# Transposed softmax values, per-tile decay sums and a one-pass meta tile in a hybrid attention block

## The diff under test

The value product of the softmax part works on probabilities divided by their denominator; the values are the stationary operand and the result comes out transposed, once per tile instead of once per round. The chunks of 64 frames and the meta tokens are separate operands. Log decays are summed and multiplied per tile of 256 columns. The meta tokens stand three times in the edge tile, and masks in `valid` pick their high and low parts, so that one pass over 128 rows adds all three products. The orders of the engines' instructions change as well (those of TensorE are shown). New buffers, semaphores and the moved weight rows are left out.

```diff
+            if i == PRE:
+                hi, lo = x_slot(x_hi, i), x_slot(x_lo, i)
+                nc.vector.tensor_scalar(lo, hi.bitcast(F32), vld[:, V_HI_X:V_HI_X + 1], None, ALU.mult).then_inc(x_mix, 1)
+                dve.wait_ge(x_mix, 1)
+                nc.vector.scalar_tensor_tensor(out=lo, in0=x_in[:, (EDGE + 1 + i) % 2, :], scalar=vld[:, V_LO_X:V_LO_X + 1],
+                                               in1=lo.bitcast(F32), op0=ALU.mult, op1=ALU.add).then_inc(x_lo_ready, 1)
+                return
...
+        def decay_sum(pe, i):
+
+            if i % 2 == 0:
+                pe.wait_ge(la_lo_ready, i // 2 + 1)
+            if i == 0:
                 pe.wait_ge(own_exp, 1)
                 pe.wait_ge(carry_set, 1)
-            for i, la in enumerate((la_hi, la_lo)):
-                nc.tensor.matmul(bank[:, B_DECAY, :], later, la[:], start=g == 0 and i == 0, stop=False,
-                                 skip_group_check=True)
-            for la in (la_hi, la_lo):
-                ins = nc.tensor.matmul(bank[:, B_DECAY, Bq], ones, la[:, A], start=False, stop=True,
+            if i % 2:
+                tile_rest(pe, i - 1)
+            for n, la in enumerate((la_hi, la_lo)):
+                ins = nc.tensor.matmul(bank[:, B_DECAY, A], later, la[:, half_of(i)], start=i == 0 and n == 0, stop=n == 1,
                                        skip_group_check=True)
             ins.then_inc(decay_ready, 1)
 
-        def decay_exp(act, g):
-            cols = slice(0, GK if g == GROUPS else 2 * GK)
-            act.wait_ge(decay_ready, g + 1)
-            if g == GROUPS:
-                act.wait_ge(kdec_ready, g)
-            nc.scalar.activation(gb[:, cols], bank[:, B_DECAY, cols], ACT.Exp).then_inc(dec_out, 1)
-
-        def decay_carry(pe, g):
-
-            pe.wait_ge(dec_out, g + 1)
+        def tile_rest(pe, i):
+
+            pe.wait_ge(dec_out, i + 1)
             for la in (la_hi, la_lo):
-                nc.tensor.matmul(bank[:, B_DECAY, :], rest, la[:], start=False, stop=False, skip_group_check=True)
-            for la in (la_hi, la_lo):
-                ins = nc.tensor.matmul(bank[:, B_DECAY, A], ones, la[:, Bq], start=False, stop=True,
+                ins = nc.tensor.matmul(bank[:, B_DECAY, A], rest, la[:, half_of(i)], start=False, stop=False,
                                        skip_group_check=True)
-            ins.then_inc(carried, 1)
+            if i % 2:
+                ins.then_inc(carried, 1)
 
         def edge_decay(pe):
 
             pe.wait_ge(edge_la, 1)
-            nc.tensor.matmul(bank[:, B_DECAY, A], tri, la_edge[:], start=False, stop=True,
+            nc.tensor.matmul(bank[:, B_DECAY, A], cst[:, C_EDGE:C_EDGE + P], la_edge[:], start=False, stop=True,
                              skip_group_check=True).then_inc(decay_ready, 1)
...
+        def decay_exp(act, i):
+            act.wait_ge(decay_ready, i + 1)
+            if i == PRE:
+                act.wait_ge(kdec_ready, PRE)
+            nc.scalar.activation(gb[:, half_of(i)], bank[:, B_DECAY, A], ACT.Exp).then_inc(dec_out, 1)
+
+        def tile_keys(i):
+            return gk_own[:, EDGE, :] if i == PRE else kk[:, (i // 2) % 2, half_of(i)]
+
+        def key_decay(dve, i):
+            dve.wait_ge(dec_out, i + 1)
+            nc.vector.tensor_tensor(tile_keys(i), tile_keys(i), gb[:, half_of(i)], ALU.mult).then_inc(kdec_ready, 1)
+
+        def key_hi(act, i):
+            act.wait_ge(kdec_ready, i + 1)
+            if i > 1:
+                act.wait_ge(sum_done, i - 1)
+            nc.scalar.activation(kd_hi[:, half_of(i)], tile_keys(i), ACT.Copy).then_inc(kd_hi_ready, 1)
+
+        def key_lo(dve, i):
+            c = half_of(i)
+            dve.wait_ge(kd_hi_ready, i + 1)
+            if i == PRE:
+                dve.wait_ge(sum_done, PRE)
+                nc.vector.tensor_scalar(kd_lo[:, c], kd_hi[:, c].bitcast(F32), vld[:, V_HI:V_HI + 1], None,
+                                        ALU.mult).then_inc(edge_mix, 1)
+                dve.wait_ge(edge_mix, 1)
+                nc.vector.scalar_tensor_tensor(out=kd_lo[:, c], in0=tile_keys(i), scalar=vld[:, V_LO:V_LO + 1],
+                                               in1=kd_lo[:, c].bitcast(F32), op0=ALU.mult, op1=ALU.add).then_inc(kd_lo_ready, 1)
+                return
+            nc.vector.tensor_tensor(kd_lo[:, c], tile_keys(i), kd_hi[:, c].bitcast(F32), ALU.subtract).then_inc(kd_lo_ready, 1)
 
...
         def prefix_sum(pe, i, pairs=(0, 1)):
 
-            pe.wait_ge(kd_lo_ready, i // 2 + 1)
+            pe.wait_ge(kd_lo_ready, i + 1)
             pe.wait_ge(x_lo_ready, i + 1)
             if i == 0 and 0 in pairs:
-                pe.wait_ge(swa_out, 4)
                 pe.wait_ge(exp_done, 4)
-                pe.wait_ge(pt_prev_out, 4)
+            if i == 0 and 1 in pairs:
+                pe.wait_ge(swa_out, OWN)
+                pe.wait_ge(pt_out, 4)
             for p in pairs:
                 c = slice((i % 2) * GK + p * P, (i % 2) * GK + (p + 1) * P)
                 for half in range(2):
                     h = slice(half * HALF, (half + 1) * HALF)
-                    ins = three_pass(bank[:, B_SUM + 2 * p + half, :], kd_hi[:, c], kd_lo[:, c], x_slot(x_hi, i)[:, h],
-                                     x_slot(x_lo, i)[:, h], i == 0, i == PRE)
+                    o = bank[:, B_SUM + 2 * p + half, :]
+                    if i == PRE:
+                        ins = nc.tensor.matmul(o, kd_lo[:, c], x_slot(x_lo, i)[:, h], start=False, stop=True)
+                    else:
+                        ins = three_pass(o, kd_hi[:, c], kd_lo[:, c], x_slot(x_hi, i)[:, h], x_slot(x_lo, i)[:, h],
+                                         i == 0, False)
             if 1 in pairs:
                 ins.then_inc(sum_done, 1)
...
+        def normalise(dve, s):
+            r = s % 2
             dve.wait_ge(exp_done, s + 1)
             nc.vector.tensor_tensor(denom[:, r, :], rowsum[:, r, :], esink[:, r, :], ALU.add).then_inc(denom_ready, 1)
             dve.wait_ge(denom_ready, 2 * s + 1)
             nc.vector.reciprocal(rden[:, r, :], denom[:, r, :]).then_inc(denom_ready, 1)
             dve.wait_ge(denom_ready, 2 * s + 2)
             if s == 0:
+                dve.wait_ge(zeros_set, 2)
+            else:
+                dve.wait_ge(pt_ready, s)
+            nc.vector.tensor_tensor(pn[:].rearrange("p h (a n) -> p h a n", a=2),
+                                    probs[:].rearrange("p h (a n) -> p h a n", a=2)[:, :, :, 0:CH],
+                                    rden[:, r, :].unsqueeze(2).unsqueeze(3).to_broadcast([P, 4, 2, CH]), ALU.mult)
+            nc.vector.tensor_tensor(pm[:].rearrange("p (j g) m -> p g j m", g=2)[:, :, :, 0:META],
+                                    probs[:, :, CH:PREV].rearrange("p (g j) m -> p g j m", g=2),
+                                    rden[:, r, :].rearrange("p (g j) -> p g j", g=2).unsqueeze(3).to_broadcast([P, 2, 2, META]),
+                                    ALU.mult).then_inc(pn_ready, 1)
+
+        def prob_transposes(pe, s):
+            pe.wait_ge(pn_ready, s + 1)
+            if s == 0:
+                pe.wait_ge(q_sb_out, 2)
+            else:
+                pe.wait_ge(pt_out, s)
+                if s % 2 == 0:
+                    pe.wait_ge(swa_out, s // 2)
+            for i in range(4):
+                nc.tensor.transpose(bank[:, B_PT, i * P:(i + 1) * P], pn[:, i, :], ident)
+            nc.tensor.transpose(bank[:, B_PTMETA, 0:P], pm[:].rearrange("p h m -> p (h m)"), ident).then_inc(pt_ready, 1)
+
+        def probs_out(act, s):
+            act.wait_ge(pt_ready, s + 1)
+            if s == 2:
+                act.wait_ge(pv_ready, 1)
+            nc.scalar.activation(pt[:].rearrange("p (g s n) -> p g s n", g=2, s=2)[:, :, s % 2, :],
+                                 bank[:, B_PT, :].rearrange("p (g n) -> p g n", g=2), ACT.Copy)
+            nc.scalar.activation(pt_meta[:, s % 2, :], bank[:, B_PTMETA, 0:P], ACT.Copy).then_inc(pt_out, 1)
+
+        def weighted_values(pe, t):
+            pe.wait_ge(pt_out, 2 * t + 2)
+            if t == 0:
+                pe.wait_ge(values_out, 1)
+            for j in range(2):
+                nc.tensor.matmul(bank[:, B_PT, :].rearrange("p (s j q) -> p s j q", s=2, j=2)[:, :, j, :], v_meta[:, j, :],
+                                 pt_meta[:], start=j == 0, stop=False, skip_group_check=True)
+            for i in range(2):
+                q = slice(i * CH, (i + 1) * CH)
+                for g in range(2):
+                    r = slice(g * DH, (g + 1) * DH)
+                    v = kvg_tok[:, t * HALF + P + g * DH:t * HALF + P + (g + 1) * DH] if i else v_even[:, t, r]
+                    p = pt[:, g * HALF:(g + 1) * HALF].rearrange("p (h q) -> p h q", q=P)[:, :, q]
+                    ins = nc.tensor.matmul(bank[r, B_PT, :].rearrange("p (h q) -> p h q", q=P)[:, :, q], v, p, start=False, stop=True,
+                                           skip_group_check=True)
```

(216 more changed lines are left out.)

89 lines of the change are left out of this document (34 added, 55 removed).

## The program it belongs to

```python
# softmax attention, per chunk c: keys = meta chunk, chunk c-1, chunk c
s = einsum('bnqhgd,bnkhd->bnhgqk', qb, keys) * scale      # masked
m = maximum(max(s, -1), sink); p = exp(s - m)
p = p / (sum(p, -1) + exp(sink - m))
o = einsum('bnhgqk,bnkhd->bnqhgd', p, vals)
# GLA, per chunk of 64
cum = cumsum(log_a, axis=2); total = cum[:, :, -1]
kdec = kc * exp(total[:, :, None] - cum)
U = einsum('bncht,bnchv->bnhtv', kdec, vc)                # S = exp(total) * S + U
o = einsum('bncht,bnhtv->bnchv', qc, S_all)
mix = concatenate([swa_out, rms_norm(gla_o) * silu(gg)]) @ w_out
h = h + mix; h = h + (silu(hn2 @ w_gate) * (hn2 @ w_up)) @ w_down
out = rms_norm(h, final_norm_w)
```

## The kernel as it stood

| | |
|---|---|
| median of 3 executions | 420.55 us (420.44 to 436.84) |
| profiled execution, slowest core | span 415.9 us (all cores 412.0 to 415.9) |
| TensorE busy | 401.9 us (97%), 2301 matmul records |
| VectorE busy | 253.8 us (61%), 372 instructions |
| ScalarE busy | 223.0 us (54%), 351 instructions |
| share of the chain of waits | PE 90%, DMA 3%, DVE 1%, ACT 1% |
| matmuls of `three_pass` in the chain (L333, L334, L335) | 27%, 26%, 26% |
| memory traffic | 69.77 MB, mean 168 GB/s |

### One profiled run, no edit

How to read it: one execution, slowest core, us unless ns; L and a number is a source line. 1 busy time by engine, 2 the same in 40 slices (tenths; PEclk the granted TensorE clock), 3 DMA queues, 4 the chain that set the end, 5 groups by cost and what they waited for, 6 DMA issues and landing times.

```text
span 415.9 us, 5985 instructions; the slowest of 8 cores (412.0 to 415.9 us)
## 1 busy us (share of the span) xinstructions
PE 401.9 (97%) x2301; PEld 340.7 (82%) x2301; DVE 253.8 (61%) x372; ACT 223.0 (54%) x351; POOL 25.2 (6%) x48
## 2 busy tenths in 40 slices
PE   5989999999999999999999999999999999999993
PEld 2869989888998888889888888888888888889982
DVE  2674986666888765566868755455436445545515
ACT  3665777468678744755546645444444444434304
POOL 0000210000231200020200000000000000000001
PEclk9999999989999999999999999999999999999997
DMA  7979440734655265324642665555556555563002
GB/s 181 294 235 309 163 145 11 294 112 147 206 170 188 102 225 180 114 89 149 204 155 102 249 208 186 193 192 188 196 171 207 185 190 182 184 202 102 2 0 101
DMA packets 21770, 69.77 MB, mean 168 GB/s; under 512 B 2800, under 2 KB 4080, under 8 KB 21744
## 3 DMA queue, kind: packets, MB, share of 16 engines
q1 hardware_dynamic: 21024, 68.35, 49.5%
q10 hardware_dynamic: 720, 1.05, 1.2%
HBM read 68.35 MB, written 1.05 MB: 167 GB/s over the span
## 4 chain that ended last, share of the span: by engine, by line
PE 90%; DMA 3%; SPq 2%; issue 2%; DVE 1%; ACT 1%; POOLq 0%; POOL 0%; ACTq 0%; DVEq 0%
PE bank L333 27%; PE bank L334 26%; PE bank L335 26%; DMA stage<-in_w 3%; PE bank L1200 1%; PE bank L813 1%; PE bank L811 1%; PE bank L656 1%; SPq L446 1%; PE bank L674 1%; SPq L318 1%; PE bank L743 1%; PE bank L578 1%; PE bank L557 1%; PE bank L1147 0%
## 5 line engine op out<-in xcount | busy, mean ns | idle before, releaser
L310 DVE TENSOR_TENSOR w_lo<-stage,w_hi 128x1024 fp32r<-128x1024 f32 x48 | 58.8, 1224 | 49.0 <-ACT w_hi L301 48.6
L301 ACT ACTIVATE w_hi<-stage 128x1024 fp32r<-128x1024 f32 x48 | 51.0, 1062 | 62.4 <-PE bank L335 62.3
L333 PE MATMUL bank<-w_hi,xo_lo 128*128 128x512 f32 (+1 forms) x192 | 71.5, 372 | 4.9 <-DVE w_lo L328 3.0
L335 PE MATMUL bank<-w_hi,xo_hi 128*128 128x512 f32 (+1 forms) x192 | 70.6, 368 | 0.0
L334 PE MATMUL bank<-w_lo,xo_hi 128*128 128x512 f32 (+1 forms) x192 | 70.5, 367 | 0.0
L310 DVE TENSOR_TENSOR wkg_lo<-stage,wkg_hi 128x1024 fp32r<-128x1024 f32 x26 | 32.7, 1258 | 30.3 <-ACT wkg_hi L301 30.1
L333 PEld LDWEIGHTS bank<-w_hi,xo_lo 128*128 128x128 f32 x192 | 36.2, 188 | 12.2 <-DVE w_lo L328 4.1
L301 ACT ACTIVATE wkg_hi<-stage 128x1024 fp32r<-128x1024 f32 x26 | 27.6, 1060 | 26.9 <-PE bank L335 26.9
L335 PEld LDWEIGHTS bank<-w_hi,xo_hi 128*128 128x128 f32 x192 | 36.2, 188 | 6.1
L334 PEld LDWEIGHTS bank<-w_lo,xo_hi 128*128 128x128 f32 x192 | 36.2, 189 | 5.7
L333 PE MATMUL bank<-wkg_hi,xt_lo 128*128 128x272 f32 (+1 forms) x128 | 38.8, 303 | 0.0
(11 more groups left out here) (208 smaller groups left out, 739.6 us busy)
## 6 DMA issues: line engine op xcount, KB each, us to landing
stage<-in_w SPq DMA_DIRECT2D x86, 512.0 KB, 3.7
x_in<-in_x SPq DMA_DIRECT2D x16, 512.0 KB, 4.1
xt_in<-in_xt SPq DMA_DIRECT2D x14, 512.0 KB, 4.5
stage<-in_w ACTq DMA_DIRECT2D x4, 256.0 KB, 8.0
stage<-in_w SPq DMA_DIRECT2D x4, 256.0 KB, 9.4
x_own<-in_x SPq DMA_DIRECT2D x2, 512.0 KB, 9.7
out<-x_own SPq DMA_DIRECT2D x4, 256.0 KB, 2.2
stage<-in_w SPq DMA_DIRECT2D x2, 408.0 KB, 7.8
```

Source lines behind the costliest of these rows:

```text
L301: ins = nc.scalar.activation(hi, stage[n % STAGE][:, c], ACT.Copy)
L310: ins = nc.vector.tensor_tensor(lo, stage[n % STAGE][:, c], hi.bitcast(F32), ALU.subtract)
L333: nc.tensor.matmul(o, a_l, b_h, start=first, stop=False)
L335: return nc.tensor.matmul(o, a_h, b_h, start=False, stop=last)
```

## Forecast, written ahead of the run

Ahead of the feed-forward part the kernel was taken as bound by TensorE, busy nearly throughout from 60 to 200 us. 420.5 less 10.5 us of work and 1.5 us of waits gave 408.5 us, range 404 to 413.5.

## Timing with the edit

New time over old: 0.9935, so faster.

| | before | after |
|---|---|---|
| forecast | | 408.5 us (404 to 413.5) |
| median of all executions | 422.41 us (22) | 421.09 us (22) |
| lowest execution | 417.69 us | 412.60 us |
| ratio of comparable executions | | 0.9935, 95% interval 0.9911 to 0.9959 |
| profiled execution, slowest core | 415.9 us | 415.0 us |

The kernel became 0.65% faster, where 2.9% was forecast.

A forecast was written before the change was run, and what follows sets the result against it.

The forecast's parts named there:

- 1.5 us of waits: TensorE's waits for probability copies and lost clock: 1.5 us gained on balance, not the whole 2.5 us.
- together 10.5 us, all on the path: TensorE work ahead of the feed-forward part: value product, transposes, decay sums and meta save 10.5 us, all shortening the span.
- The named rival: Groups: TensorE waits for exp, multiply, high, low part, 1.5 us in seven groups, plus lower clock: 421 us; within 2% 0.17.
- Attention and first decays: Stage from key transposes to first prefix sum: 5.0 us shorter, and 1.5 us more for waits.
- The value product: Softmax part: fp32 calls take 5.3 us in all instead of 8.5 us, saving 3.2 us.
- 1.3 us forecast for transposes: Attention: transposes of probabilities fall from 32 to 20, saving 1.3 us.
- 0.5 us for the first decays: Decay sums of the first group, inside the attention stage: 0.45 us saved, as in each of seven groups.
- the 0.7 us of a probability copy: Attention: TensorE waited 0.7 us for a probability copy before the change, part of the 2.5 us of possible gain.
- The 1.8 us lost to the clock: Window from 80 us before the change: granted clock 0.91, some 1.8 us lost, part of the 2.5 us of possible gain.
- Meta in one pass: Meta tokens: eight 512-column matmuls fewer on TensorE, saving 1.9 us.
- Transposes before the output projection: Softmax part before the output projection: its eight transposes go, saving 0.9 us.
- Decay sums: Seven groups: 1.4 us per group becomes eight records of 0.12 us, saving 0.45 us each, 3.2 us in all.

The follow-up runs named there:

- A third order: The changed kernel with early ranks, the x tile ahead of the weights, x split ahead of xt split and x load ahead of xt load: ratio 0.983.
- both edits: The changed kernel with early rank transpose on all three engines and the x tile ahead of the weights: one comparable execution, 408.95 us.

## Afterwards

### Why the prediction was wrong

The prediction held that up to 200 us the kernel is bound by TensorE, so that every matmul taken out of its stream shortens the span: 10.5 us of work and 1.5 us of waits, 408.5 us in all. Measured was 0.9935 of the time before.

**Main cause.** The step that failed is "together 10.5 us, all on the path". In the seven groups of earlier tiles TensorE was full before (busy for all 88.0 us of this stage on one core), but a ring through the other engines was nearly as long. It goes from the logits of the decay gates through the gate functions, the split of a tile and the squares on ScalarE, the factor of the norm on GpSimd and the copy of keys and gate ranks on VectorE to the next key projection on TensorE. (The gate ranks are the narrow product from which the logits are made.) The change made this ring the longer one: per group 13.7 us against 13.4, with TensorE waiting 0.5 us in five groups. The group stage took 90.6 to 91.7 us on the six cores of full clock without a fall, against 88.0 to 88.5 before on cores without one; forecast were 2.7 us less than before.

Two parts of the change made it so together. The first is TensorE's order: it transposes the gate ranks behind half a prefix sum and computes the logits later. In the kernel before, this order alone lengthened the stage to 94.8 to 97.3 us and the kernel by 1.3%. The second is where the decays stand. In the kernel before, exp, product and splits of a group's decays ran beside the last key projection and were done, at 94.9 us on one core, before the ranks were transposed at 95.6. With decays of single tiles the sum of the odd tile comes behind the last key projection, and its exp, product and two splits stand right ahead of the rank copies in the queues of ScalarE and VectorE. With TensorE's order alone put back, the stage was still 89.5 to 90.1 us on the four cores without late loads (93.0 to 95.3 on the others). With the ranks early on all three engines it was 87.4 to 89.9 us on five of six cores, 87.4 to 87.7 where no load was late, and typical cores ended 3.5 us earlier. The Trainium skill's page "TensorE: Matmul & The Clock Gate", section "Architectural detail: the array is 16× 32×32, not 1× 128×128", states that the queues of ScalarE and VectorE are strictly first in, first out. The trace agrees: with TensorE's order alone put back, the low part of the ranks starts at 90.99 us, when the key's low part, begun at 90.53, is done.

**The slowest core.** Two of eight cores in the profiled execution took 97.2 and 97.6 us for this stage. On one of them an x tile landed 12.3 us after its issue, behind three weight loads; TensorE waited 2.3 us, the granted clock was 0.75 from 88 to 92 us and 0.82 in the 4 us behind, and the core ended at 415.0 us where the best ended at 405.4. An xt tile issued between the weights was late as well. With both tiles issued ahead of the weights no core of full clock showed this wait, none of 22 in three versions, where 8 of 22 had it in three versions with the old order. The Trainium skill's page "DMA: Bandwidth & Descriptors", section "Queues, rings and completion order", states that each DMA engine takes the descriptors of a ring in order. The trace agrees as far as it shows: 12.3 us for the tile behind the weights, 4.7 us for the median x tile of that core. The prediction read one core and took its stages for all; that the maximum over eight cores can hang on an outlier was in none of its terms.

**The named rival.** The prediction's counter-case was TensorE waiting in each group for the short chain of the single tile's decays, 1.5 us in seven groups, plus a lower clock, back to 421 us. The time came out near that (0.9935 of 420.55 us is 417.8 us), but by another way: TensorE waited 0.5 us in five groups, not for the decayed keys but for the key copies behind gates, squares and norm factor, and in this stage the clock fell on two of eight cores. The prediction counted work on TensorE and didn't add up the latency of the loop through the other engines.

**Term by term.** Attention and first decays: 5.9 us gained, where about 6.5 us were forecast with the waits. That this came out close is in part luck, as two terms were off against each other. The value product was undersized: 3.7 us after instead of 5.3, so 4.8 us saved instead of 3.2. With the 1.3 us forecast for transposes and the 0.5 us for the first decays that makes 6.6, more than the 5.9 measured, so of the 1.5 us for waits nothing came here. The prediction read the 0.7 us of a probability copy as TensorE's wait; the wait was 0.2 us, as TensorE still had decay sums to do. The 1.8 us lost to the clock were real on the core it read, but in the group stage, and four of eight cores did not lose them. Meta in one pass: 1.4 us instead of 1.9. Transposes before the output projection: 0.9 us, as forecast. These three stages were shorter by the same amount on every core, to 0.2 us. Decay sums: of 3.2 us, the 2.7 us outside the first group did not come.

**What the sum was worth.** With ranks early and the x tile first, the one comparable execution took 408.95 us (418.25 in the median of the kernel before beside it), and the median core ended 8.9 us earlier than in the kernel before. Of these, 8.0 us are the three stages outside the groups; the groups took 87.0 to 88.5 us, no longer than before but not 2.7 us shorter. TensorE was busy for 86.3 and 86.5 us of them on two cores, against 88.0 before, so its own records show 1.5 to 1.7 us less and not 2.7; why is open. That version no longer had a core far behind the others, so the gain of the typical core was there at the slowest as well. That its time is what was forecast does not make the sum right: the value product gave more than its term, the groups less.

### What to carry to other kernels

That TensorE is 100% busy in a loop says nothing of how far the next limit is. Before removing work from it, add up one turn of the loop through the other engines, load and queue positions included, and compare it with the period. When an operation is cut into smaller ones, look at what waits behind them in the same queue. With several cores, read the stages of all of them; here a load issued behind bulk weights cost little on six cores and set the time on one of the other two.

### What the runs showed of the hardware

- In the changed kernel, four fp32 calls of 256 columns with a stationary operand of 64 columns, on alternating halves of the output, took 1.01 us together, 0.25 us each; with 128 stationary columns one took 0.43 us (0.86 us for two).
- After a wait of 0.5 us the first matmul record took 0.36 us in the chain, the next ones 0.12 us.
- The 16 loads of x tiles, 512 KB each, landed after 4.7 us in the median and 13.3 us at most on one core, in one execution.
- A wait of TensorE of about 2 us was followed by a lower granted clock on one core (2.3 us, then 0.75) and not on another (2.0 us with TensorE's order alone put back, then 1.00).
- A third order, with the x split first, ran slower (92.0 us in the groups) but alike on all eight cores, to 0.1 us; the faster orders spread over 1.5 us (both edits) and 4.3 us (ranks early alone, cores of full clock).
